# Straight-line code for the eight experts, with 8 raw weight slots in place of 11 and 4 split buffers in place of 3

### What does this kernel compute?

```python
D_MODEL, SEQ, D_FF, N_EXPERTS, TOP_K = 1024, 256, 2816, 8, 2

def swiglu(x, w_gate_up, w_down):
    gu = x @ w_gate_up
    g, u = jnp.split(gu, 2, axis=-1)
    return (jax.nn.silu(g) * u) @ w_down

def moe_swiglu(x, w_router, w_gate_up, w_down):
    logits = (x @ w_router).astype(jnp.float32)
    top_vals, top_idx = lax.top_k(logits, TOP_K)
    gates = jax.nn.softmax(top_vals, axis=-1)
    combine = jnp.sum(jax.nn.one_hot(top_idx, N_EXPERTS, dtype=jnp.float32)
                      * gates[..., None], axis=-2).astype(x.dtype)
    out = jnp.zeros_like(x)
    for e in range(N_EXPERTS):
        out = out + combine[..., e:e + 1] * swiglu(x, w_gate_up[e], w_down[e])
    return out
```

### Which lines change?

The constants are changed, and on ScalarE, VectorE and TensorE the loop over experts is replaced by eight written-out experts, in the first pass and in the second. SyncE keeps its loop of loads, now 33 rounds of 8 loads in place of 24 rounds of 11. The five slots that the attentions borrow stay five. `AHEAD` stays 3.

```diff
-RING_PRE = 6
-RING = 11
-SPLIT = 3
+RING_PRE = 3
+RING = 8
+SPLIT = 4
...
                 hi_moe(0, m0 + AHEAD + 3)
                 hi_moe(0, m0 + AHEAD + 4)
-                with act.Fori(0, EXPERTS // 2 - 1) as it:
-                    for p in range(2):
-                        expert(it, e0 + p, False)
-                expert(0, e0 + EXPERTS - 2, False)
-                expert(0, e0 + EXPERTS - 1, True)
+                for e in range(EXPERTS):
+                    expert(0, e0 + e, e == EXPERTS - 1)
...
                 lo_moe(0, m0 + AHEAD + 3)
                 lo_moe(0, m0 + AHEAD + 4)
-                with dve.Fori(0, EXPERTS // 2 - 1) as it:
-                    for p in range(2):
-                        expert(it, e0 + p, False)
-                expert(0, e0 + EXPERTS - 2, False)
-                expert(0, e0 + EXPERTS - 1, True)
+                for e in range(EXPERTS):
+                    expert(0, e0 + e, e == EXPERTS - 1)
...
                 gate_up(0, n0 + 1, 1)
                 down(0, n0)
-                with pe.Fori(0, EXPERTS // 2 - 1) as it:
-                    for p in range(2):
-                        expert(it, e0 + p, False)
-                expert(0, e0 + EXPERTS - 2, False)
-                expert(0, e0 + EXPERTS - 1, True)
+                for e in range(EXPERTS):
+                    expert(0, e0 + e, e == EXPERTS - 1)
```

### What does the profiler show before the change?

How to read it: one execution, slowest core, us unless ns; L and a number is a source line. 1 busy time by engine, 2 the same in 40 slices (tenths; PEclk the granted TensorE clock), 3 DMA queues, 4 the chain that set the end, 5 groups by cost and what they waited for, 6 DMA issues and landing times.

```text
span 1345.5 us, 17748 instructions
## 1 busy us (share of the span) xinstructions
PE 1276.4 (95%) x6104; PEld 1053.8 (78%) x6104; DVE 968.8 (72%) x1167; ACT 848.1 (63%) x964; POOL 214.6 (16%) x94
## 2 busy tenths in 40 slices
PE   7998999999999889999998999999999999999994
PEld 6787788888787677888886888887788888888883
DVE  5686543333533647889888789989789989989984
ACT  5456554444556646767776667767577777677773
POOL 5561355555434010000000000000000000000000
PEclk9999999999999998999999999999999999999997
DMA  9351345555351057989989789989789989989941
GB/s 365 133 183 68 115 168 188 188 187 189 127 186 65 32 229 299 365 317 357 371 319 355 282 319 369 357 315 371 283 314 371 344 327 369 345 334 369 356 183 49
DMA packets 49489, 351.94 MB, mean 262 GB/s; under 512 B 5872, under 2 KB 6144, under 8 KB 7040
## 3 DMA queue, kind: packets, MB, share of 16 engines
q1 hardware_dynamic: 49376, 350.80, 69.9%
q10 hardware_dynamic: 32, 0.02, 0.0%
HBM read 349.73 MB, written 1.05 MB: 261 GB/s over the span
## 4 chain that ended last, share of the span: by engine, by line
PE 83%; DVE 7%; ACT 4%; issue 4%; DMA 1%; DVEq 0%; SPq 0%; ACTq 0%
PE ps L1218 25%; PE ps L1220 25%; PE ps L1219 25%; PE ps L1472 2%; DVE w_lo L1028 2%; PE ps L1496 1%; ACT w_hi L649 1%; DVE x_lo L1055 1%; DVE scratch L913 1%; ACT scratch L575 1%; ACT w_hi L433 1%; DMA raw<-pre_stream 1%; PE ps L1337 1%; PE ps L1300 1%; DVE x_lo L769 0%
## 5 line engine op out<-in xcount | busy, mean ns | idle before, releaser
L1028 DVE TENSOR_TENSOR w_lo<-raw,w_hi 128x2048 fp32r<-128x2048 f32 x261 | 596.4, 2289 | 73.5 <-ACT w_hi L649 67.7
L649 ACT ACTIVATE w_hi<-raw 128x2048 fp32r<-128x2048 f32 x261 | 499.3, 1918 | 43.0 <-PE ps L1220 43.0
L1218 PE MATMUL ps<-w_hi,x_hi 128*128 128x512 f32 x1152 | 462.0, 401 | 16.8 <-DVE w_lo L1028 15.7
L1220 PE MATMUL ps<-w_hi,x_lo 128*128 128x512 f32 x1152 | 451.5, 392 | 0.0
L1219 PE MATMUL ps<-w_lo,x_hi 128*128 128x512 f32 x1152 | 450.6, 391 | 0.0
L1218 PEld LDWEIGHTS ps<-w_hi,x_hi 128*128 128x128 f32 x1152 | 217.4, 189 | 61.5 <-DVE w_lo L1028 18.2
L742 DVE TENSOR_TENSOR w_lo<-raw,w_hi 128x1408 fp32r<-128x1408 f32 (+3 forms) x73 | 128.9, 1769 | 183.4 <-ACT w_hi L433 183.4
L1220 PEld LDWEIGHTS ps<-w_hi,x_lo 128*128 128x128 f32 x1152 | 217.1, 188 | 46.6
L1219 PEld LDWEIGHTS ps<-w_lo,x_hi 128*128 128x128 f32 x1152 | 217.7, 189 | 41.9
L433 ACT ACTIVATE w_hi<-raw 128x2048 fp32r<-128x2048 f32 (+2 forms) x73 | 135.2, 1855 | 150.5 <-PE ps L1220 150.0
L1167 POOL TENSOR_TENSOR w_lo<-raw,w_hi 128x640 fp32r<-128x640 f32 (+2 forms) x70 | 184.9, 2642 | 263.5 <-ACT w_hi L433 263.4
(11 more groups left out here) (168 smaller groups left out, 833.7 us busy)
## 6 DMA issues: line engine op xcount, KB each, us to landing
raw<-moe_stream SPq DMA_DIRECT2D x264, 1024.0 KB, 6.2
raw<-pre_stream SPq DMA_DIRECT2D x67, 1024.0 KB, 5.0
h<-x SPq DMA_DIRECT2D x1, 1024.0 KB, 4.9
out<-xhat SPq DMA_DIRECT2D x2, 512.0 KB, 2.7
cst<-consts SPq DMA_DIRECT2D x1, 576.0 KB, 9.6
raw<-final_norm SPq DMA_DIRECT2D x1, 512.0 KB, 3.6
raw<-pre_stream SPq DMA_DIRECT2D x1, 288.0 KB, 6.7
cst<-consts SPq DMA_DIRECT2D x1, 64.0 KB, 1.9
```

Source lines behind the costliest of these rows:

```text
L649: nc.scalar.activation(w_hi[:, (PRE + m) % SPLIT, :], raw_at(s, UNIT), ACT.Copy).then_inc(hi_made, 1)
L1028: nc.vector.tensor_tensor(w_lo[:, i, :], raw_at(s, UNIT), w_hi[:, i, :].bitcast(F32), ALU.subtract).then_inc(lo_made_dve, 1)
L1218: pe.matmul(dst, xh, wh, start=first, stop=False)
L1220: return pe.matmul(dst, xl, wh, start=False, stop=last)
```

### What were the times without the change?

| | before |
|---|---|
| median of 3 runs | 1349.59 us (1349.47 to 1350.8) |
| profiled execution: its own time, its span | 1347.25 us, 1345.5 us |
| TensorE (PE) busy | 1276.4 us (95%) |
| VectorE (DVE) busy | 968.8 us (72%) |
| ScalarE (ACT) busy | 848.1 us (63%) |
| HBM read | 349.73 MB, 261 GB/s over the span |
| share of PE in the chain that ended last | 83% |

### What was expected?

The prediction took TensorE to set the pace in the mixture, with 33 units of matmuls per expert. Sum: 1349.6 - 14.9 (jumps) - 2 (split buffer) + 1 (ring) = 1333.7 us, range 1328 to 1340 us.

### What happened to the run time?

Run time went down by 1.3%.

| | before | after |
|---|---|---|
| median | 1349.53 us (4 runs, 1347.49 to 1350.8) | 1331.45 us (4 runs, 1329.86 to 1332.61) |
| profiled execution: its own time, its span | 1347.25 us, 1345.5 us | 1331.36 us, 1329.6 us |

The ratio is 0.9867 with a 95% interval of 0.9851 to 0.9882: 18.1 us faster by the medians.

A forecast was written before the change was run, and what follows sets the result against it.

The forecast's parts named there:

- fourth split buffer: Mixture: ScalarE starts a unit earlier, bringing back 1 to 3 us of TensorE's other waits for w_lo.
- the stop at the jump: At the mixture's loop jump all three engines nearly stop, then PE waits for w_lo; about 10 us for two jumps.
- two jumps of TensorE back to the head of its loop: Mixture: surplus of 8.0 and 6.9 us over 99.7 us between experts, all 14.9 us expected back.
- The shorter ring: Start of mixture and pre stream: fewer units ahead, but the ring is always full; 1 us lost allowed.
- a ring that runs dry: At mixture start or near the DMA limit, two or three gaps at 7.5 us end at 1353 us; slower 0.03.
- The small terms: Fourth split buffer in the mixture, 2 us gained; shorter ring at mixture start and pre stream, 1 us lost.

### Why was the prediction right, and where it was not?

The forecast was 1333.7 us in a range of 1328 to 1340 us, and the changed kernel took 1331.45 us against 1349.53 us. Direction and size held; the gain of the fourth split buffer came from another place than the forecast said, and VectorE was wrongly given a part in the stop at the jump.

**The main cause: two jumps of TensorE back to the head of its loop.** The prediction priced them at 14.9 us, from the distance between the same instruction of neighbouring experts: 107.7 and 106.6 us where a jump lay between, 99.7 us where none did. With the loops alone written out and all constants kept, the kernel took 1334.31 us against 1349.55 us, 15.2 us less, and every distance in the mixture became 99.7 or 99.8 us. That is 7.6 us for each jump; in the traces the way from expert 0 to expert 7 fell from 713.2 to 698.3 us, by the 14.9 us forecast. Reading the price from distances was the right choice, since it holds both parts of the cost: before the change the idle gaps on TensorE were 4.9 and 5.3 us, and behind each of them some matmuls started 0.43 us apart where 0.23 us is usual, with a granted clock of 0.79 of full speed on average around the first gap, a mix of the levels 2.4 GHz and 1.2 GHz. The gaps alone would have given 10.2 us. The restarts behind the two gaps, in the trace of before (start, duration; in brackets the idle time):

```profile
736.92 0.79 PE L1218 MATMUL ps<-w_hi,x_hi 128*128 128x512 f32 x1 [4.91 <-DVE w_lo L1028]
...
737.93 0.63 PE L1220 MATMUL ps<-w_hi,x_lo 128*128 128x512 f32 x1
738.36 0.63 PE L1218 MATMUL ps<-w_hi,x_hi 128*128 128x512 f32 x1
...
944.58 0.79 PE L1218 MATMUL ps<-w_hi,x_hi 128*128 128x512 f32 x1 [5.29 <-DVE w_lo L1028]
```

**Whose jump it was.** The prediction said that all three engines come to a near stop at the jump and that TensorE then waits for VectorE's low part of a weight unit. The first half was too broad: in the 10 us around the first jump VectorE was still busy 6.82 us. The second half was wrong: TensorE stops by itself, and the others run out of work because of it. With TensorE's loop alone kept the kernel took 1349.94 us (nothing gained), and with ScalarE's and VectorE's loops alone kept 1334.89 us (nearly all gained). ScalarE's and VectorE's jumps cost nothing that shows in the time; after its jump ScalarE still waited 2.1 us for TensorE. The profile of before does name VectorE's low part as what TensorE waited for. But with only TensorE looping, TensorE restarted behind the first jump at 738.70 us, before the instruction so named had ended at 738.82 us, and the profile called the gap "issue"; the low part that it needed had been there since 731.69 us. The name in the wait was a coincidence of times.

**A jump as such is cheap, the far one is not.** Eight short jumps back over two transposes, with those transposes doubled, took 1336.22 us against 1334.31 us without them, and 0.2 us per expert in the trace; the jump over two experts' code, more than 900 matmuls, costs 7.6 us. The far jump makes the core read code again: one instruction queue moved 56 packets of 16 KB in the two kernels in which TensorE loops over the experts, and 51 in all six in which it does not, the one with the short jumps included. That fits what the Trainium skill says under "Runtime: NRT & Kernel Launch", section Instruction fetch mechanics: fetching runs ahead in sequence only, and a taken branch whose target has left the window held on the engine stalls for a fetch. The traces agree: two far jumps add five packets, and around the first jump three packets move in 20 us, one of them inside the gap, where one moves in the kernel with TensorE written out. How the 4.7 to 5.3 us of a gap divide is not shown, nor where between two transposes and 900 matmuls the cost begins.

**The fourth split buffer: about the right size by luck, in the wrong place.** The prediction expected 1 to 3 us from TensorE's remaining waits for the low parts in the mixture. That step failed. Seven waits of 0.8 us stood there with three buffers and stand there with four (5.5 and 5.6 us in total): they come once per expert, where ScalarE and VectorE put the next expert's tokens out of PSUM between two splits, and the order of the splits in their programs is the same with either number of buffers. The gain came before the mixture, which takes 698.3 us from expert 0 to expert 7 with three buffers and 698.4 us with four. With the short ring and three buffers the kernel took 1334.33 us, a ratio of 0.9886 to before; with the changed constants but ScalarE's old wait ahead of the mixture 1335.49 us, a ratio of 0.9885; the change itself has 0.9867. By the medians the buffer is worth 2.9 us, but the intervals of the ratios overlap, so the size is uncertain. In the traces it is 3.4 us. 1.9 us of it is one wait of TensorE (1.8 us) at the end of the dense block, which is gone because ScalarE no longer holds at a split with silu work behind it. Most of the rest is the router's matmuls, which ran at the upper clock with the change (0.12 us apart) and mostly at the lower with three buffers (0.21 us apart). Whether the buffer causes that second part stays open.

**The shorter ring.** The prediction argued that the DMA queue always waits for a free slot and a load lands in 6.2 us, so 8 slots are enough, and allowed 1 us of loss. The argument held, and the loss is nil within the scatter: 1334.33 us with 8 slots and 1334.31 us with 11, with loops written out in both. The rival, a ring that runs dry and stops TensorE two or three times, did not come to pass: the queue still waited for free slots 253 times, and TensorE had no gap from it. The forecast priced that rival loosely: two gaps of 7.5 us on top of 1333.7 us end at 1348.7 us, still ahead of before, and only three end behind it, at 1356.2 us.

So the sum of the forecast, 14.9 + 2 - 1 us of gain, met 14.9 us from the jumps in the traces, about 3 us from the buffer and no loss. The small terms were each off by about 1 us, both towards a slower kernel, and the kernel came out 2.3 us under the forecast.

### What carries over to other kernels?

Price a loop's jump on the engine that sets the pace by the distance between the same instruction in neighbouring iterations, with and without a jump between them; that includes the slow clock behind the gap, which the idle time leaves out. If only that engine's code is written out, nearly all of the gain is there; engines that run several units ahead can keep their loops, and a loop as short as two transposes may stay even on the pacing engine. A deeper buffer helped here where the in-order program of the engine that fills it holds other work behind the wait, so look for it there too; it did nothing where the consumer waits for a producer that is busy with other work. And do not take the name of the releaser on trust: check that the buffer named is the one that the restarted instruction needs.

### What did the runs show of the hardware?

- A jump back over two experts' code stops TensorE for 4.7 to 5.3 us; about 6 to 12 matmuls behind it start 0.43 us apart in place of 0.23 us, with a granted clock of 0.79 on average in the 10 us around the first jump.
- Two such jumps add five packets of 16 KB on one instruction queue (56 against 51); eight short jumps add none.
- A jump back over two transposes costs at most 0.2 us, the doubled transposes included. The Trainium skill, "Advanced Engine Details and Errata", section Control Flow Timing, gives a compare-and-branch about 108 ns, which fits the short jump; the gap at the long one took over forty times as much.
- The releaser that the profile names for a gap can be chance. In two traces with TensorE looping, three of the four gaps were put down to VectorE's w_lo, which had ended 0.1 to 0.5 us before the restart; at the fourth it ended 0.1 us after the restart, and the gap was put down to "issue".
